# The side work of a filter stage laid out in single steps: modulation chunks first, rows of x afterwards

**Profile.** One profiled execution on the slowest core, in us unless ns is written; L12 is line 12 of the kernel. 1 busy time (PEld: TensorE's weight loads), 2 busy tenths in 40 slices (PEclk: granted clock), 3 DMA queues, 4 the chain that ended last, 5 costly groups with the idle time before them and its releaser, 6 DMA issues.

```text
span 2735.5 us, 38631 instructions; the slowest of 8 cores (2711.8 to 2735.5 us)
## 1 busy us (share of the span) xinstructions
PE 2607.9 (95%) x14686; PEld 1398.6 (51%) x14932; DVE 1359.6 (50%) x2850; ACT 961.1 (35%) x2003; POOL 192.4 (7%) x304
## 2 busy tenths in 40 slices
PE   7688999998999999999999999999999999999998
PEld 3355455555555555555554455555555555444443
DVE  5468666668888862222215565555555555101103
ACT  5465465564333321111114554444444444101001
POOL 3224000000000000000000000000000000000000
PEclk9798999999999999999999999999999999999999
DMA  9886666645465446423246323333333333766987
GB/s 202 180 184 156 124 115 121 127 90 110 100 123 113 99 88 107 84 56 70 53 110 185 139 62 62 62 62 62 62 62 62 62 62 62 149 121 119 220 187 190
DMA packets 65937, 301.30 MB, mean 110 GB/s; under 512 B 6139, under 2 KB 22043, under 8 KB 36188
## 3 DMA queue, kind: packets, MB, share of 16 engines
q0 software_dynamic: 31536, 208.88, 43.6%
q1 hardware_dynamic: 34220, 89.93, 10.1%
HBM read 470.87 MB, written 36.77 MB: 186 GB/s over the span
## 4 chain that ended last, share of the span: by engine, by line
PE 87%; DVE 5%; DMA 4%; issue 2%; ACT 2%; DVEq 0%; POOL 0%; SPq 0%; ACTq 0%; POOLq 0%
PE pb L702 51%; PE pb L1274 12%; PE pb L900 10%; PE pb L1211 5%; PE pb L780 1%; DMA ring<-wdn 1%; DMA adec1x<-dscr 1%; PE pb L744 1%; PE pb L1104 1%; PE pb L1103 1%; PE pb L864 1%; PE pb L821 1%; PE pb L834 1%; PE pb L1044 0%; DMA ring<-wout 0%
## 5 line engine op out<-in xcount | busy, mean ns | idle before, releaser
L702 PE MATMUL pb<-h,ring 128*128 128x512 bf16 (+1 forms) x4140 | 757.9, 343 | 7.6 <-ACT uraw L1670 3.2
L702 PEld LDWEIGHTS pb<-h,ring 128*128 128x128 bf16 x4224 | 412.5, 98 | 352.2 <-issue 3.8
L702 PE MATMUL pb<-hT,ring 128*128 128x512 bf16 (+1 forms) x2252 | 425.0, 344 | 6.3 <-ACT raw1x L1528 2.4
L702 PEld LDWEIGHTS pb<-hT,ring 128*128 128x128 bf16 x2304 | 224.5, 98 | 191.7 <-issue 9.1
L900 PE MATMUL pb<-ring,hT 128*128 128x512 bf16 x1241 | 282.5, 380 | 2.4 <-issue 0.3
L1274 PE MATMUL pb<-ring,actB 128*128 128x512 bf16 x978 | 222.3, 381 | 5.9 <-DMA ring<-wdn 4.8
L900 PEld LDWEIGHTS pb<-ring,hT 128*128 128x128 bf16 x1280 | 121.9, 98 | 141.7 <-issue 7.2
L1274 PEld LDWEIGHTS pb<-ring,actB 128*128 128x128 bf16 x1000 | 97.8, 98 | 124.6 <-issue 8.3
L1670 ACT ACTIVATE uraw<-pb 128x512 f32<-128x512 f32 (+1 forms) x264 | 137.6, 521 | 62.4 <-DVE ob L2015 28.4
L1667 ACT ACTIVATE ob<-pb,cpack 128x512 f32<-128x512 f32 x132 | 81.4, 616 | 200.9 <-PE pb L702 200.9
L2015 DVE SCALAR_TENSOR_TENSOR ob<-uraw,cpack,ob 128x2 f32<-128x2 f32 (+1 forms) x176 | 146.8, 877 | 0.0
(11 more groups left out here) (410 smaller groups left out, 3462.0 us busy)
## 6 DMA issues: line engine op xcount, KB each, us to landing
ring<-wada POOLq DMA_DIRECT2D x48, 1024.0 KB, 10.5
ring<-wup POOLq DMA_DIRECT2D x44, 1024.0 KB, 8.2
ring<-wdn POOLq DMA_DIRECT2D x40, 1024.0 KB, 11.1
ring<-wqkvg POOLq DMA_DIRECT2D x16, 1024.0 KB, 13.8
ring<-wmg POOLq DMA_DIRECT2D x16, 1024.0 KB, 8.9
ring<-whyA POOLq DMA_DIRECT2D x8, 1024.0 KB, 16.8
half<-wmb POOLq DMA_DIRECT2D x16, 512.0 KB, 9.6
ring<-wout POOLq DMA_DIRECT2D x8, 1024.0 KB, 20.9
```

The costliest lines, as they stand in the source:

```text
L702: last = self.pe.matmul(out, l, x, start=(i == 0), stop=(i == len(pairs) - 1))
```

**Starting point.**

| what | before |
|---|---|
| time, median of three runs (lowest to highest) | 2735.32 us (2733.01 to 2737.38) |
| the profiled execution's own time | 2736.53 us |
| its span, slowest of 8 cores (the others from 2711.8) | 2735.5 us |
| TensorE busy | 2607.9 us (95%) |
| VectorE / ScalarE / GpSimd busy | 1359.6 / 961.1 / 192.4 us (50 / 35 / 7%) |
| granted TensorE clock, mean of the slowest core | 0.982 of full speed |
| DMA moved, mean rate over the span | 301.30 MB, 110 GB/s |
| the chain that ended last, by engine | PE 87%, DVE 5%, DMA 4%, issue 2%, ACT 2% |

**Computes.**

```python
mod = silu(c) @ w_ada + b_ada                      # 2048 x 12288, for two vectors c
h = rmsnorm(x, g_pre_m) * (1.0 + scale_m) + shift_m

h_ = sin(fr[0] * (z @ w1 + b1)); h_ = sin(fr[1] * (h_ @ w2 + b2))
k = (h_ @ w3 + b3) * exp(-t * abs(decay))          # the taps, 1024 positions, 4 x 1024 channels
k = k / (sum(abs(k), axis=0) + FILTER_EPS)
kf = rfft(k)                                       # as products with cos and sin tables
proj = h @ w_in                                    # the next stage
```

**Change tried.** The table `SIDE` of items with fixed lengths gives way to a list of single steps (`side_plan`), eleven for each block. The eight modulation chunks come first (five steps each, from step 4), then the ten tiles of x (four steps each). A tile's two halves are modulated as they leave the transposes: in place of one copy of 128x1024 by VectorE and one by ScalarE there are eight operations of 128x128 on each, with a scale and a bias for each chunk of channels; the later in-place modulation of `hT` on VectorE and GpSimd is gone, and `ret_A` waits for the tile's two halves. The tables `cfG` and `sfG` come from memory as bf16 (packed in pairs) and no longer as float32. The loads of `w3s` and `adec` from block 2 on are issued by ScalarE and no longer by SyncE, the decays as a broadcast of 512 columns and one row of 256; those of block 1 are issued at the start. In `filt`, ScalarE takes the absolute values ahead of the spectra's copies, and some spectra steps are one earlier; the wait for bank 1 in `sums` moves from step 0 to step 1.

```diff
+def _pairs(a):
+
+    u = np.ascontiguousarray(a, np.float32).view(np.uint32)
+    h = ((u + 0x7FFF + ((u >> 16) & 1)) >> 16).astype(np.uint16)
+    return np.ascontiguousarray(h).view(np.float32)
...
-        m["cfG"], m["sfG"] = _ptile(cg), _ptile(sg)
+        m["cfG"], m["sfG"] = _pairs(_ptile(cg)), _pairs(_ptile(sg))
...
-SIDE = [(("x", 0), ("x", 1)), (("x", 2), ("m", 0), ("m", 1)), (("x", 3), ("m", 2)), (("x", 4), ("m", 3), ("x", 5)), (("x", 6), ("m", 4)),
-        (("x", 7), ("m", 5), ("x", 8)), (("x", 9), ("m", 6)), (("m", 7), ("r", 0), ("h", 0)), (("h", 1), ("h", 2))]
-SIDE_STEPS = {"x": 4, "m": 3, "r": 6, "h": 4}
+SIDE_ORDER = [("m", i) for i in range(8)] + [("x", i) for i in range(NT)]
+
+
+def side_plan():
+
+    at = [[] for _ in range(100)]
+    pos = 4
+    for kind, i in SIDE_ORDER:
+        if kind == "x":
+            for k, op in enumerate(("T0", "C0", "T1", "C1")):
+                at[pos + k].append((op, i))
+            at[pos - 2].append(("Z", i))
+            at[pos - 4].append(("N", i))
+            at[pos - 1].append(("L", i))
+            pos += 4
+        else:
+            for k, op in enumerate(("M0", "M1", "R", "F", "V")):
+                at[pos + k].append((op, i))
+            at[pos + 2].append(("U0", i))
+            at[pos + 3].append(("U1", i))
+            if i == 7:
+                for k in range(6):
+                    at[pos - 8 + k].append(("r", k))
+            pos += 5
+    at[pos].append(("E", 0))
+    while not at[-1]:
+        at.pop()
+    return at
+
+
+SIDE_STEPS = side_plan()
+SIDE = [SIDE_STEPS[11 * cb:11 * cb + 11] for cb in range(8)] + [SIDE_STEPS[88:]]
...
@@ TensorE: side
     def side(self, items):
         q, at, up, m = self.q, self.at, self.up, self.m
-        for kind, i in items:
-            if kind == "m":
-                self.mod_half(i, 0, 0, True)
-                yield
-                self.mod_half(i, 0, 1, True)
-                yield
-                self.mod_fin(i, 0, m.mrow0)
-                yield
-            elif kind == "x":
-                yield
-                yield
-                for half in range(2):
+        for step in items:
+            for op, i in step:
+                if op in ("M0", "M1"):
+                    self.mod_half(i, 0, int(op == "M1"), True)
+                elif op == "F":
+                    self.mod_fin(i, 0, m.mrow0)
+                elif op in ("T0", "T1"):
+                    half = int(op == "T1")
                     q.wait_ge(*at("v_xn", i))
                     q.wait_ge(*at("v_const", "ident"))
                     self.x_trans(m.xn[i % 2], half, 0).then_inc(*up("p_xt", i, half))
                     self.free[0] = ("a_xe" if half else "v_xe", i)
-                    yield
-            else:
-                yield from steps(SIDE_STEPS[kind])
+            yield
...
@@ TensorE: ret_A
-            q.wait_ge(*at("v_hm", ti // 4))
-            if ti < 8:
-                q.wait_ge(*at("g_hm", ti // 4))
+            q.wait_ge(*at("v_xe", ti))
+            q.wait_ge(*at("a_xe", ti))
...
@@ ScalarE: loads, filt, side
+    def w3load(self, cb):
+        self.q.wait_ge(*self.at("p_taps", cb - 2, TT - 1))
+        self.dma(out=self.m.w3s[cb % 2][:], in_=self.din["w3b"][cb]).then_inc(*self.fill(f"d_w3_{cb % 2}", cb))
+
+    def decay_load(self, cb):
+        self.q.wait_ge(*self.at("a_env", cb - 2, TT - 1))
+        self.q.wait_ge(*self.at("v_br", cb - 2))
+        self.dma(out=self.m.adec[cb % 2][0:1, 512:768], in_=self.d.dscr[cb:cb + 1, 512:768]).then_inc(*self.fill(f"d_ad_{cb % 2}", cb, "bias"))
+        self.dma(out=self.m.adec[cb % 2][:, 0:512], in_=self.d.dscr[cb:cb + 1, 0:512].partition_broadcast(128)).then_inc(*self.fill(f"d_ad_{cb % 2}", cb))
...
+            if cb < 8:
+                if n >= 4:
+                    q.wait_ge(*at("p_sums", (n - 4) // TT, (n - 4) % TT))
+                act(m.habs[n % 4][:], m.hts[n % 2][:], AF.Abs)._wait_ge(*at("v_H", cb, t)).then_inc(*up("a_abs", cb, t))
+            for c, gt in spec_steps(n, {4: 1, 0: 3, 1: 5, 2: 6, 3: 7}):
                 k = c * 5 + ORDER.index(gt)
                 if k >= 2:
                     q.wait_ge(*at("v_K", (k - 2) // 5, ORDER[(k - 2) % 5], 1))
                 act(m.Cs[k % 2][:], m.pbank[spec_bank(c, gt, 1)][:, :], AF.Copy)._wait_ge(*at("p_spec", c, gt, 1)).then_inc(*up("a_Cs", c, gt))
-            if cb < 8:
-                if n >= 4:
-                    q.wait_ge(*at("p_sums", (n - 4) // TT, (n - 4) % TT))
-                act(m.habs[n % 4][:], m.hts[n % 2][:], AF.Abs)._wait_ge(*at("v_H", cb, t)).then_inc(*up("a_abs", cb, t))
+            if t == 0 and 1 <= cb < 7:
+                self.w3load(cb + 1)
+            if t == 3 and 1 <= cb < 7:
+                self.decay_load(cb + 1)
...
+        for step in items:
+            for op, i in step:
+                if op == "R":
+                    self.mod_fin(i, 0, m.mrow0)
+                elif op == "C1":
+                    g = 0 if i < 8 else 1
+                    q.wait_ge(*at("v_vec", 0, 1))
+                    q.wait_ge(*at("p_xt", i, 1))
+                    for k in range(8):
+                        last = act(m.hT[:, 8 + k, i * 128:(i + 1) * 128], m.pbf[0][:, k * 128:(k + 1) * 128], AF.Identity, bias=m.modT[:, 8 + k, g:g + 1],
+                                   scale=m.vec[:, 0, g, 8 + k:9 + k])
+                    last.then_inc(*up("a_xe", i))
+                elif op == "N":
+                    if i >= 2:
+                        q.wait_ge(*at("p_xt", i - 2, 1))
+                    q.wait_ge(*at("v_zero", "ssx"))
+                    act(m.xn[i % 2][:], m.xin[i % 2][:], AF.Square, accum_out=m.ssx[:, i:i + 1])._wait_ge(*at(f"d_x{i % 2}", i)).then_inc(*up("a_norm", 0, i))
+                    q.wait_ge(*at("v_const", "eps"))
+                    act(m.ssx[:, i:i + 1], m.ssx[:, i:i + 1], AF.Ln, bias=m.eps[:, 0:1], scale=1.0 / D)._wait_ge(*at("a_norm", 0, i)).then_inc(*up("a_norm", 1, i))
+                    act(m.ssx[:, i:i + 1], m.ssx[:, i:i + 1], AF.Exp, scale=-0.5)._wait_ge(*at("a_norm", 1, i)).then_inc(*up("a_norm", 2, i))
+                elif op == "r":
+                    next(self.cols, None)
+            yield
...
@@ VectorE: filt, side
-            for c, gt in spec_steps(n, {4: 4, 0: 5, 1: 7, 2: 8, 3: 9}):
+            for c, gt in spec_steps(n, {4: 4, 0: 5, 1: 6, 2: 7, 3: 8}):
...
     def side(self, items):
         v, q, at, up, m = self.v, self.q, self.at, self.up, self.m
-        for kind, i in items:
-            if kind == "m":
-                yield
-                yield
-                yield
-                self.mod_fin(i, 0)
-                if i == 7:
-                    for s in range(2):
-                        v.scalar_tensor_tensor(m.vec[:, 0, s, :], m.modT[:, 16:32, s], 1.0, m.gnorm[:, 0, :], ALU.add, ALU.mult)._wait_ge(*at("v_mod", 7)).then_inc(*up("v_vec", 0, s))
-            elif kind == "x":
-                yield
-                v.tensor_scalar(m.xn[i % 2][:], m.xin[i % 2][:], m.ssx[:, i:i + 1], None, ALU.mult)._wait_ge(*at("a_norm", 2, i)).then_inc(*up("v_xn", i))
-                yield
-                v.tensor_copy(m.hT[:, 0:8, i * 128:(i + 1) * 128], m.pbf[0].rearrange("p (k t) -> p k t", t=128))._wait_ge(*at("p_xt", i, 0)).then_inc(*up("v_xe", i))
-                yield
-                yield
-            elif kind == "r":
-                yield from self.ret_cols()
-            else:
-                end = min(4 * i + 3, NT - 1)
-                for k in range(4):
-                    if k == 0:
-                        q.wait_ge(*at("v_vec", 0, 1))
-                        q.wait_ge(*at("a_xe", end))
-                        q.wait_ge(*at("v_xe", end))
-                    last = self.modulate(m.hT, i, 0, range(4 * k, 4 * k + 4, 2 if i < 2 else 1))
-                    if k == 3:
-                        last.then_inc(*up("v_hm", i))
-                    yield
+        for step in items:
+            for op, i in step:
+                if op == "V":
+                    self.mod_fin(i, 0)
+                    if i == 7:
+                        for s in range(2):
+                            v.scalar_tensor_tensor(m.vec[:, 0, s, :], m.modT[:, 16:32, s], 1.0, m.gnorm[:, 0, :], ALU.add, ALU.mult)._wait_ge(
+                                *at("v_mod", 7)).then_inc(*up("v_vec", 0, s))
+                elif op == "C0":
+                    g = 0 if i < 8 else 1
+                    q.wait_ge(*at("v_vec", 0, 1))
+                    q.wait_ge(*at("p_xt", i, 0))
+                    for k in range(8):
+                        last = v.tensor_scalar(m.hT[:, k, i * 128:(i + 1) * 128], m.pbf[0][:, k * 128:(k + 1) * 128], m.vec[:, 0, g, k:k + 1], m.modT[:, k, g:g + 1],
+                                               ALU.mult, ALU.add)
+                    last.then_inc(*up("v_xe", i))
+                elif op == "Z":
```

(110 more changed lines are left out.)

**Estimate beforehand.** TensorE was taken to pace the filter stage (about the first 285 us) between stalls. The terms 12 - 2 + 8 - 2 = 16 us gained, all later stages unchanged, gave 2719 us, between 2698 and 2737.

**After the run.** Slower: a run takes 0.59% more time than it did.

The changed kernel took 2751.6 us, the middle of three runs (2751.07 to 2752.62), beside 2734.57 us before: a ratio of 1.0059, 95% interval 1.0045 to 1.0073, so 16 us slower.

The account below looks back on a forecast made before the run.

Parts of the forecast that it names:

- Most of the stall goes: 12 us: Filter stage, 80 to 113 us: the stall on the next odd block's decays cost about 14 us; about 12 us goes.
- The queues stay nearly full; 2 us of waits: First half of the filter stage: modulation pieces come faster, DMA queues stay nearly full, 2 us of waits left.
- The in-place modulation goes: 8 us gained at the end: Filter stage, 240 to 285 us: VectorE's 13.8 us in-place modulation goes, two and a half tiles of x come; 8 us gained.
- ScalarE's bursts: 2 us lost: Filter stage's second half: ScalarE does 29 us of small operations for 10, reaches 85 to 90% busy, delays envelopes; 2 us lost.
- strongest counter-case: Filter stage: ScalarE, 90% busy and sharing bank 0, paces the second half; full queues stall decays again; 2744 us, chance 0.15.

**Why the prediction was wrong.**

**The outcome and its causes.** The prediction was 2719 us, the time 2752. The main cause is that the change packs the modulation weights, and the first heads' weights behind them, into the first 160 us, where GpSimd's queue then holds 91.5% of the DMA engines; TensorE waits 22.2 us for those weights, and small transfers on SyncE's queue take over 40 us. With half of those weights loaded the kernel took 2707.4 us, some 43 less than the changed one, and the first of the stage's eight blocks ended at 43.6 us in place of 57.7 (core 2). With the four pieces of the first heads asked for later, and nothing else altered, the fourth block fell from 42.2 to 27.6 us; the whole gained only 5.5 us (2745.0 us), since other waits took the place: on core 7 one for a tile of x, on the slowest core the one for the normaliser's row (2 KB) again. A second cause of about 20 us, which cancels what the new second half would have gained, is the split of the evictions out of PSUM (for each half tile eight operations of 128x128 in place of one copy): with one plain copy a half tile on each engine the kernel took 2731.2 us. The other parts of the change (tables as bf16, the new order of ScalarE's absolute values and of the spectra's steps) were not taken alone. Other numbers of blocks here are of core 7, the slowest in the profile of the changed kernel.

**"Most of the stall goes: 12 us."** This step failed. The wait for the decays did go: it is no longer in the chain, and their new issue alone, put into the kernel before, made that 6.6 us faster. But the stretch, the third block, became only 2.6 us shorter (48.1 to 45.5 us). The prediction read the 37.5 us as the delay of one load and not as the speed of SyncE's whole queue beside a busy weight queue; the next transfer in it, a store of 2 KB that VectorE must see landed, took 44.7 us. With that wait removed too, by a second buffer, the time did not fall (2754.8 us): stores of the spectra and a tile of x were waited for next.

**"The queues stay nearly full; 2 us of waits."** This is the term that was sized worst, and the 2 us had no working behind them. The fullness was foreseen (DMA share 1.0), its price was not: 9.8 us in the first block, where the first weights landed 28.8 us after they were asked for, and 12.8 us in the fourth. The rows at hand held the warning: in the stalled stretch before the share was 1.02, and a load of 384 KB took 37.5 us. The change keeps the engines that full until 160 us and gives nine tenths of them to the weights.

**"The in-place modulation goes: 8 us gained at the end."** Right in kind, too large: from the seventh start of the normaliser (VectorE's step on the sums, once a block) to the projections it was 31.1 us in place of 35.7, on the eight cores 28.9 to 31.4 in place of 35.7 to 36.2. The forecast took the modulation's 13.8 us off VectorE, but the evictions brought it back: 13.8 us and 6.9 us of copies before, 21.0 us of small operations now.

**"ScalarE's bursts: 2 us lost."** Far too small: 20 us by the run with copies. ScalarE's work was right, 29.0 us for 80 operations; its share was put at 85 to 90%, where the prediction's own terms (77.4 us and 19 more in 127) make 76%, and it came to 82% (89.3 of 109 us, from 174 to 283 us). Left out were VectorE's eighty, 21.0 us in place of 6.9, and that both engines empty one PSUM bank in turn, so that a tile's pieces follow each other. With ScalarE's half alone as a copy 11.1 of the 19.9 us came back; the rest is VectorE's, by difference. The prediction named ScalarE's bursts and full queues together as its strongest counter-case, at 2744 us and with a chance of 0.15; the traces show both at work, though in the full queue it was the weights and the row's store that were waited for, not the decays.

**The sum.** Forecast 12 - 2 + 8 - 2 = 16 us gained. Up to the projections: 4.6 us gained in the second and third blocks, 22.6 lost in the first and fourth, 4.9 lost net behind them, 0.2 at the end: 23 us lost. The slowest core's projections began 18.9 us later (275.2 to 294.1), and the time rose by 16 to 17.

**What to carry to other kernels.**

A transfer that lands late at a DMA share near 1.0 is a sign of the queue, not of itself: before moving it, list what else goes through that queue and which engine waits in order for each, and expect the next on the list to take its place. Weights pulled forward crowd out what is needed soon; put what is needed late (here the next stage's weights) behind the crowd, and look what it meets there. Compare the packets of the queues as well: here both got through as many, so that the one with 1.3 KB packets moved less than a fifth of what the one with 7.3 KB moved.

Splitting an eviction so that it does one more thing costs the pieces on both engines and the time that the bank stays taken; price both engines, then the chain through the bank.

**What the runs showed of the hardware.**

Why a small store is so slow beside the weights can be read from packets. From 82 to 131 us of the changed kernel (core 7), while SyncE's queue held a 1 MB store of spectra, from 88 us on the normaliser's 2 KB store behind it and later more of the spectra, GpSimd's queue with the weights (q0) and SyncE's (q1) moved this (packets, MB, share of 16 engines):

```profile
q0 software_dynamic: 928, 6.78, 88.4%
q1 hardware_dynamic: 928, 1.25, 8.2%
```

The packets are as many, and so they are on each of the eight cores to within 2. They are not as large: 6.78 MB / 928 = 7.3 KB against 1.3 KB, and by the shares a packet of q0 held an engine 0.75 us and one of q1 0.07. The Trainium skill ("DMA: Bandwidth & Descriptors", section "Queues, rings and completion order") says that a DMA engine takes turns between its queues packet by packet. The trace agrees. Packet for packet, the queue of small packets gets a share as small as its packets: 1.25 MB in 49 us, 26 GB/s. In the kernel before, from 57 to 76 us on its slowest core, 343 and 341 packets went through, but q1's were of 4.3 KB, and it had 24.0% of the engines. No run changed the size of q1's packets alone, so what larger ones would give back here is not shown.

ScalarE's operation of 128x128 out of PSUM with a scale and a bias took 0.47 us, and eight in a row 2.9 us, against 1.02 us for one plain copy of 128x1024. The Trainium skill ("ScalarE: Activation LUTs", section "Rules for kernel authors") gives about 0.3 us an operation and 0.83 ns an element; an estimate from it is 8 x (0.3 + 128 x 0.00083) = 3.2 us, which the trace roughly bears out.

A lower clock followed a stall: TensorE ran no matmul from 160 to 175 us, while VectorE waited a second time for the 2 KB store, and the same eight products of a spectrum then took twice as long as later on (changed kernel, chain):

```profile
184.80 1.71 PE pb L816 x8
...
243.38 0.87 PE pb L816 x8
```

The granted clock was 0.54 from 175 to 188 us, near the lower of its two levels of 1.2 and 2.4 GHz, and 0.88 from 188 to 200. Not every fall had such a stall ahead of it: from 235 to 245 us it was 0.67, and from 200 to 235 us TensorE had been busy 26.3 of 35 us at 0.94.
